# Second layer of a hybrid decoder step: slabs and key groups in another order, and the samples' probabilities turned beside a slab

## The diff under test

It is in layer 1, and where code is shared, layer 0 keeps its old form. TensorE's order becomes q0, q1, q2 with the memory rows beside it, kv1 with the query blocks, group 0 with `value_rows` in its middle, kv0, group 1 with `gates_turned`, qm, group 2 with `key_rows`, mkv0, group 3 with `new_key`, mkv1 with `score_turns` at its steps 10 to 14, then the late rows of the memory. The key groups use banks 0 to 3 and the slabs from kv1 on banks 4 to 7. The plan follows: each set of four `k` units, then two weight units, with no slots named, and `mk` behind mkv. The gates stand in two lots of 64 DMAs, behind `q` 4 and behind `kv` 3. `LF` and `kp` get places of their own, so that the second half of `Qz` is cleared at once. VectorE turns eight key units before it sums the gates, makes the new key's product while group 3 runs, copies it out of its bank, and goes straight on to the softmax; ScalarE's exponential and the copies of the turned probabilities stand ahead of the drain of mkv1.

```diff
-GATES_AFTER = {("kv", 2): (0, 1, 2), ("mem", 0): (3, 4), ("q", 5): (5, 6, 7)}
+GATES_AFTER = {("q", 4): (0, 1, 2, 3), ("kv", 3): (4, 5, 6, 7)}
...
-        u = units("f", [0]) + units("q", range(4)) + units("kv", range(2, 4)) + units("mem", [0])
-        u += units("q", range(4, 6), 1, 0) + units("kv", [0], 1, 5) + units("kv", [1], 1, 2)
-        for x, name in enumerate(("qm", "mkv", "mkv", "mk")):
-            k, n = (2 if x == 2 else 0), (4 if name == "mk" else 1)
-            u += units("k", range(4 * x, 4 * x + 2), 8, 3) + units("k", range(4 * x + 2, 4 * x + 4), 8, 0)
-            u += units(name, [k], n, 5) + units(name, [k + 1], n, 2)
-        u += units("v", range(16), 8, 3) + units("mv", range(2), 4)
+        u = units("f", [0]) + units("q", range(6)) + units("mem", [0]) + units("kv", range(2, 4)) + units("k", range(4), 8)
+        u += units("kv", range(2)) + units("k", range(4, 8), 8) + units("qm", range(2)) + units("k", range(8, 12), 8)
+        u += units("mkv", range(2)) + units("k", range(12, 16), 8) + units("mkv", range(2, 4)) + units("mk", range(2), 4)
+        u += units("v", range(16), 8) + units("mv", range(2), 4)
...
-            return (0, 4)[layer]
+            return 0
...
                 if layer == 1:
-                    pool.wait_ge(S("lf_copied"), 4)
                     pool.memset(a.Qz[1], 0.0).then_inc(S("zeroed"), 1)
...
+            def score_turns(layer, a, j):
+
+                bank = key_banks(layer)
+                if j == 0:
+                    pe.wait_ge(S("s_norm"), 2 * layer + 1)
+                if j < 4:
+                    for pg in range(4):
+                        mm = pe.transpose(B[bank + j][:, pg * P:(pg + 1) * P], a.S[:, (4 * j + pg) * P:(4 * j + pg + 1) * P], ident)
+                else:
+                    if layer == 1:
+                        pe.wait_ge(S("s_turned_copied"), 5 * layer + 1)
+                    bank = bank if layer == 1 else other_banks(layer) + 2
+                    mm = pe.transpose(B[bank][0:NB, 0:P], a.epn, ident)
+                mm.then_inc(S("s_turned"), 1)
...
+                    if group == 1:
+                        pe.wait_ge(S("lf_copied"), 4)
+                    if group == 3:
+                        pe.wait_ge(S("keys_made"), 27)
...
+                    slab(layer, "kv", 1, Xc, T, 4, blocks)
+                    key_products(layer, a, 0, lambda: value_rows(a))
+                    slab(layer, "kv", 0, Xc, T, 4)
+                    key_products(layer, a, 1, lambda: gates_turned(a))
+                    slab(layer, "qm", 0, Xc, T, 4)
+                    key_products(layer, a, 2, lambda: key_rows(a))
+                    slab(layer, "mkv", 0, Ac, SEQ, 4)
+                    key_products(layer, a, 3, lambda: new_key(layer, a).then_inc(S("k_scores"), 1))
+                    slab(layer, "mkv", 1, Ac, SEQ, 4, turned_scores)
+                    late_rows(layer, a)
...
                 slab(layer, "mkv", 0, heads(a.memK, 4, SEQ), SEQ, late)
+                if layer == 1:
+                    score_exp(layer, a)
+                    turned_scores(layer, a)
                 slab(layer, "mkv", 1, heads(a.mvT, 4, SEQ), SEQ, late)
                 act.sem_inc(S("memory_done"), 1)
...
-                    turn_keys(layer, range(4))
+                    turn_keys(layer, range(8))
                     cached_gates(a)
-                    turn_keys(layer, range(4, 16))
+                    turn_keys(layer, range(8, 16))
                     new_keys(layer, a)
```

More of the change, by code:

```diff
@@ L754, in own_rows, with value_rows @@
                     natural(srcs[v], a.nk, t, 0)
[L756 to L764, removed]
+            def value_rows(a):
+                pe.wait_ge(S("slab_copied"), cnt["slab"])
+                for t in range(3):
+                    natural(a.vT, a.nk, t, other_banks(1))
@@ L765, in gates_turned @@
+            def gates_turned(a):
+                pe.wait_ge(S("slab_copied"), cnt["slab"])
+                pe.wait_ge(S("lf_ready"), 3)
+                for j in range(4):
                     for pg in range(4):
-                        mm = pe.transpose(B[6 + j % 2][:, pg * P:(pg + 1) * P], a.LF[:, (4 * j + pg) * P:(4 * j + pg + 1) * P],
-                                          ident)
+                        mm = pe.transpose(B[other_banks(1) + j][:, pg * P:(pg + 1) * P],
+                                          a.LF[:, (4 * j + pg) * P:(4 * j + pg + 1) * P], ident)
@@ L768, in gates_turned, with key_rows, new_key @@
                     mm.then_inc(S("lf_turned"), 1)
+            def key_rows(a):
+                pe.wait_ge(S("slab_copied"), cnt["slab"])
+                for t in range(3):
+                    natural(a.kT, a.nk, t, other_banks(1))
+            def new_key(layer, a):
+                pe.wait_ge(S("slab_copied"), cnt["slab"])
+                pe.wait_ge(S("keys_made"), (9, 26)[layer])
+                return pe.matmul(B[other_banks(layer) + 2][:, 0:1], a.kp, cst("ones")[:, 0:1], start=True, stop=(layer == 1))
@@ L770, in query_blocks @@
             def query_blocks(layer, a):
                 pe.wait_ge(S("natural_copied"), cnt["natural"])
+                pe.wait_ge(S("slab_copied"), cnt["slab"] - 1)
                 new = a.qT.rearrange("p (h t) -> p h t", t=T)[:, :, SEQ:T]
@@ L986, in sample_scores @@
                 pe.wait_ge(S("natural_copied"), cnt["natural"])
-                pe.wait_ge(S("keys_made"), (9, 26)[layer])
-                new = pe.matmul(B[other + 2][:, 0:1], a.kp, cst("ones")[:, 0:1], start=True, stop=(layer == 1))
                 if layer == 0:
-                    new = cached_mask(a)
-                new.then_inc(S("k_scores"), 1)
+                    new_key(layer, a)
+                    cached_mask(a).then_inc(S("k_scores"), 1)
                 base = layer * KM_STEPS
@@ L1020, in sample_scores @@
                 mem_product(NB - 1).then_inc(S("km_scores"), 1)
[L1022 to L1027, removed]
+                if layer == 0:
+                    for j in range(5):
+                        score_turns(layer, a, j)
             def attention(layer, a):
@@ L2188, in sample_softmax @@
                     arrived(dve, 0, "q", 3)
-                dve.wait_ge(S("k_scores"), layer + 1)
+                if layer == 0:
+                    dve.wait_ge(S("k_scores"), 1)
+                    new = B[other + 2][:, 0:1]
+                else:
+                    dve.wait_ge(S("k_scores"), 2)
+                    new = a.st[:, 14:15]
+                    dve.tensor_copy(new, B[other + 2][:, 0:1]).then_inc(S("keys_made"), 1)
+                    dve.wait_ge(S("keys_made"), 27)
+                    left(dve, 1, "k", 15)
                 rows = a.S[:, 0:PAST].rearrange("p (g r j) -> p g r j", r=4, j=32)
```

74 lines of the change are left out of this document (39 added, 35 removed).

## The program it belongs to

```python
def fox_attend(qg, k, v, c_q, c_k, pos_q, pos_k):
    s = jnp.einsum('bqkgd,blkd->bkgql', qg, k).astype(F32) * (HEAD_DIM ** -0.5)
    s = s + c_q.transpose(0, 2, 3, 1)[..., None] - c_k.transpose(0, 2, 3, 1)[..., None, :]
    s = jnp.where(pos_k[None, :] <= pos_q[:, None], s, NEG_INF)
    p = jax.nn.softmax(s, axis=-1).astype(v.dtype)
    return jnp.einsum('bkgql,blkd->bqkgd', p, v)

def mem_attend(qm, mk, mv):
    s = jnp.einsum('bqhd,bmhd->bhqm', qm, mk).astype(F32) * (HEAD_DIM ** -0.5)
    return jnp.einsum('bhqm,bmhd->bqhd', jax.nn.softmax(s, axis=-1), mv)
```

## Baseline

| | us |
|---|---|
| median of 3 runs (2155.51, 2162.24, 2163.68) | 2162.24 |
| the profiled execution | 2156.36 |
| its span from first to last instruction | 2154.3 |
| TensorE busy in the span | 2072.8 |
| VectorE, ScalarE, GpSimd busy | 770.5, 386.2, 8.2 |
| mean DMA rate | 301 GB/s |

### Profiler output for the unedited kernel

How to read it: one execution, slowest core, us unless ns; L and a number is a source line. 1 busy time by engine, 2 the same in 40 slices (tenths; PEclk the granted TensorE clock), 3 DMA queues, 4 the chain that set the end, 5 groups by cost and what they waited for, 6 DMA issues and landing times.

```text
span 2154.3 us, 33966 instructions
## 1 busy us (share of the span) xinstructions
PE 2072.8 (96%) x13432; PEld 1301.5 (60%) x13432; DVE 770.5 (36%) x1268; ACT 386.2 (18%) x932; POOL 8.2 (0%) x11
## 2 busy tenths in 40 slices
PE   8999998899999999999989999899999999999999
PEld 7778886788744435343478867656887344443434
DVE  0239997501662221221320433532027412222223
ACT  1220104410421001010221100333004211010122
POOL 0000000000000000000000000000000000000000
PEclk9999999999999999999999999999999999999999
DMA  9735578784269999999945778899441999999994
GB/s 281 244 118 157 175 258 255 237 322 156 79 264 413 417 431 421 425 427 414 390 129 147 284 274 294 323 387 372 182 156 40 397 426 422 427 416 427 421 428 185
DMA packets 213858, 647.43 MB, mean 301 GB/s; under 512 B 55400, under 2 KB 88953, under 8 KB 184161
## 3 DMA queue, kind: packets, MB, share of 16 engines
q1 hardware_dynamic: 199105, 638.18, 77.0%
q10 hardware_dynamic: 14624, 7.48, 1.4%
HBM read 639.62 MB, written 5.96 MB: 300 GB/s over the span
## 4 chain that ended last, share of the span: by engine, by line
PE 79%; DMA 11%; SPq 6%; issue 2%; DVE 1%; ACT 1%; DVEq 0%
PE bank L728 19%; PE bank L1422 15%; PE bank L1221 11%; PE bank L1469 9%; DMA ring<-in_w_down 6%; PE bank L1483 6%; SPq L421 4%; PE bank L1395 4%; DMA ring<-in_w_up 3%; PE bank L961 2%; PE bank L1093 2%; DMA ring<-in_cache_b_k 1%; PE bank L1305 1%; PE bank L1075 1%; PE bank L848 1%
## 5 line engine op out<-in xcount | busy, mean ns | idle before, releaser
L1422 PE MATMUL bank<-ring,AT 128*64 128x512 f32 x2048 | 457.5, 596 | 11.2 <-DMA ring<-in_w_up 8.1
L728 PE MATMUL bank<-X,ring 128*128 128x264 f32 x1664 | 386.4, 390 | 6.2 <-ACT X L1848 6.2
L728 PEld LDWEIGHTS bank<-X,ring 128*128 128x128 f32 x1664 | 313.2, 191 | 64.0 <-issue 13.3
L1422 PEld LDWEIGHTS bank<-ring,AT 128*64 128x64 f32 x2048 | 144.2, 137 | 285.1 <-issue 278.5
L1595 ACT ACTIVATE arena<-bank 128x512 f32<-128x512 f32 (+9 forms) x307 | 135.1, 478 | 738.1 <-PE bank L728 254.1
L1469 PE MATMUL bank<-ring,arena 128*64 128x512 f32 x1024 | 226.4, 598 | 21.3 <-ACT arena L1595 13.8
L2557 DVE TENSOR_TENSOR X<-bank,X 128x264 f32<-128x264 f32 x256 | 110.7, 433 | 366.6 <-PE bank L1483 364.6
L1221 PE MATMUL bank<-AT,ring 128*128 128x264 f32 x1024 | 232.5, 391 | 0.0
L1221 PEld LDWEIGHTS bank<-AT,ring 128*128 128x128 f32 x1024 | 197.1, 193 | 33.7
L1469 PEld LDWEIGHTS bank<-ring,arena 128*64 128x64 f32 x1024 | 73.3, 138 | 164.1 <-issue 148.6
L2165 DVE STREAM_TRANSPOSE ring<-ring 128x4096 f32<-128x4096 f32 x24 | 106.5, 4442 | 101.3 <-DMA ring<-in_cache_b_k 101.1
(11 more groups left out here) (352 smaller groups left out, 1353.9 us busy)
## 6 DMA issues: line engine op xcount, KB each, us to landing
ring<-in_w_gate SPq DMA_DIRECT2D x64, 2048.0 KB, 16.7
ring<-in_w_up SPq DMA_DIRECT2D x48, 2048.0 KB, 15.5
ring<-in_w_down SPq DMA_DIRECT2D x48, 2048.0 KB, 13.2
ring<-in_w_o SPq DMA_DIRECT2D x16, 2048.0 KB, 13.8
ring<-in_w_up SPq DMA_DIRECT2D x32, 1024.0 KB, 7.7
ring<-in_w_down SPq DMA_DIRECT2D x32, 1024.0 KB, 15.9
ring<-in_cache_b_k SPq DMA_DIRECT2D x128, 256.0 KB, 5.4
ring<-in_cache_b_v SPq DMA_DIRECT2D x128, 256.0 KB, 7.4
```

What stands on the lines that cost most here:

```text
L728: mm = pe.matmul(B[at + f][:, 0:n_tok], u[:, c * 512 + f * P:c * 512 + (f + 1) * P], src[8 * half + c][:, 0:n_tok], start=(half == 0 and c ...
L1422: mm = pe.matmul(B[bank][64 * s:64 * s + 64, :], M.xsT[:, at:at + 64], ring[slots[s][0]][:, c * FE:(c + 1) * FE], start=(half == 0 and c = ...
```

## On the chip

Change in run time: +0.63%.

The changed kernel takes 2176.47 us, the median of 4 runs (2173.02 to 2178.09), against 2161.39 us for the kernel before in 4 runs. The ratio is **1.0063, with a 95% interval from 1.0037 to 1.009**: 15 us slower, where 12.7 was forecast. The profiled execution took 2173.02 us. In the code of the changed kernel the slab is line 725, the group 983, the transposition of a key unit 2203, ScalarE's copy 1620.

What follows compares the result with a forecast made beforehand. TensorE, on 79% of the chain, was taken as the bound, with SP's queue delaying group 0's keys. Terms -0.8 + 12.1 + 1.4 - 4.5 + 4.5 = +12.7 us on 2162.24 gave 2175 us, range 2158 to 2184.

Steps and rivals of the forecast that it cites:

- the hold of SP with a new stall of 8 to 15 us: Second rival: SP held as forecast in front of group 0, +9 to +16 us, 2171 to 2178 us; chance 0.42.
- SP in front of group 0: Before group 0: SP's gates and large loads delay the key pages to 1191.2, while TensorE arrives at 1210.4; stall 12.1 us.
- how SP is held: At loads q5 to kv3: about 4.2 MB go in freely, the last two wait; about 12 us for all four.
- the first (no hold, first key page before 1179): Rival at group 0: SP not held, lots at 0.618 us, no new stall; -0.8 us, 2161 us; chance 0.15.
- The fourth (the stalls between the groups vanish): Rival: all 9.7 us of stalls between key groups and 4 us of dips gone, none at group 0; 2148 us; chance 0.08.
- The stall itself: TensorE in front of group 0: keys ready at 1222.5 after a 31.3 us chain, TensorE there at 1210.4; 12.1 us.
- the stalls between the groups: TensorE in front of groups 1 to 3: stalls of 3.1, 2.3 and 3.5 us, 0.8 us less, clock dips staying.
- the tail: Ahead of the attention: softmax beside the last slab removes both stalls, 2.98 + 1.55 = 4.5 us.
- the drain: Behind the last slab: TensorE now waits for the slab's drain, 1.3 us with the semaphore.
- the padding: Behind the last slab: TensorE waits for ScalarE's copies, stores and padding of the memory queries, 2.1 us more idle.
- the store term: Behind the last slab: ScalarE's third copy of memory keys waits for the stores, 0 to 3 us, taken as 1.1.
- the price of a slow clock: TensorE after a stall: clock dips to 0.50, costing 1.4 us; counted once, behind the new stall at group 0.

Runs made afterwards that it cites:

- Experiment 2: The changed kernel with the gates of samples 5 to 7 (48 of 128 small loads) issued by ScalarE's queue: 2163.81 us, ratio to before 1.0028.
- experiment 1: The changed kernel with layer 1's memory keys' rows in another tile, so ScalarE's third copy need not wait for the stores: 2169.54 us, ratio to before 1.0052.
- experiment 6: The changed kernel with both memory keys' rows in another tile and 48 gate loads on ScalarE's queue: 2154.35 us, ratio to before 0.9964.
- experiments 1 to 6: Variants of the changed kernel: store off the path, gates on ScalarE, large loads split, unused products filling the stall (two runs), first two together; 2154.35 to 2176.34 us.

## Review

### Why the prediction came out as it did

The forecast for the total held: 2175 us forecast, 2176.47 measured, and the likeliest case, the hold of SP with a new stall of 8 to 15 us, is the one that came. The sum hides errors of both signs, though, so how close it came is partly luck.

- **Right: SP in front of group 0.** Forecast were SP through with `kv3` near 1147.5, the first key page at 1191.2 and TensorE at 1210.4. The trace starts layer 1 2.65 us earlier; with that added to its times they were 1144.6, 1190.8 and 1210.8. Experiment 2 shows the cause: take 48 issues off SP and the stall is gone.
- **Wrong inside it: how SP is held.** The prediction let 4.2 MB go in freely, so that the last two of the four loads wait, some 12 us for all four. The trace has three going in at 0.4 to 0.6 us each and only the fourth held, 7.70 us, so the four took 9.3 us. The 2.9 us won there were lost again behind them: from the end of the loads to the first key page it took 46.1 us, not 43.7. The two errors nearly cancel in the 1190.8.
- **Of the rivals**, the first (no hold, first key page before 1179) fell with the 1188.12 of the row. The fourth (the stalls between the groups vanish) fell with 9.58 us of them left.
- **The stall itself was put too large**, 12.1 for 10.24 us, since the first page came 0.4 us earlier, the chain from it to group 0 took 30.3 us and not 31.3, and TensorE came 0.4 us later.
- **Nearly right: the stalls between the groups.** 3.1, 2.3 and 3.5 us were forecast and 3.44, 2.65 and 3.49 came, so 0.1 us were won, not 0.8. Their clock dips did not all stay: groups 1 and 3 ran their halves at full speed.
- **Right: the tail.** Both old stalls went (4.5 us), the drain cost 1.30 of 1.3 us and the padding 2.19 of 2.1. The memory tokens were not late; TensorE turned their first rows at 1149.75 with no wait.
- **Wrong: the store term.** The step took 1.1 us, from the first layer, with 3 us as its upper end. It measured 4.72 us on TensorE, and the stage was 6.8 us shorter without it (experiment 1). The store needed 9.1 us to be seen, not 5.3. The change moves it in among the value loads, and eight pages, 2 MB, were issued from 1389.05 us, right ahead of it; in the prediction these loads were named as what the second layer had not had running, but their effect was not added to the row of the first layer. The Trainium skill, DMA: Bandwidth & Descriptors, section Issuing engines are not separate DMA queues, says that DMAs started by any engine run on the same 16 DMA engines and interleave there. The trace agrees so far: the store, issued by ScalarE at 1392.98, was seen only behind the full stretch that ends near 1399. It doesn't explain the difference, since the engines were just as full beside the first layer's store (share 1.02 from 342 to 347 us), with 128 KB pages in the queue. What was queued ahead is the likely cause of the 9.1 us; it was not tried alone.
- **Wrong: the price of a slow clock.** 1.4 us were taken from the difference of two groups. Behind 10 us of standing still half a group took 2.6 us longer, and the waits behind the last slab, for which no dip was counted, cost some 4 us more.

The same section of the Trainium skill says that the time to initiate a DMA is usually small against the DMA itself. The prediction trusted the trace instead, 0.618 us of SP for each gate load, and for loads of 6 KB experiment 2 shows that to be right: moving 48 issues to another queue was worth 13.3 us of the stage.

Put together: the terms +12.1, +1.4, -0.8, -4.5 and +4.5 became +10.2, +2.6, -0.1, -4.5 and +12 (drain and padding 3.5, store 4.7, slow records about 4), with -2.8 for the old dips in groups 1 and 3: 12.7 us forecast for a stage that grew by 18.1, in a total that grew by 15.1. The gain the change could bring was real, and experiment 6 has it: -5.5 us in the stage and 0.9964 in time, once the two new waits are gone.

### What to carry to other kernels

When work is moved earlier, follow the whole queue that feeds it: here TensorE's order improved by one slab, while the keys still stood behind 128 small issues of 0.6 us on one queue, and a second queue with room solved it. Price a wait for a store or load by what will be running at its new place, not by the same wait elsewhere. And look behind each stall of TensorE for records of the same shape that take longer: behind the 10.24 us they cost 2.6 us more, and behind the waits of 1.30, 2.19 and 4.72 us together about 4.

### What the runs showed of the hardware that was not expected

- A store of 512 KB was seen 9.1 us after its issue, right behind 2 MB of value loads, and 5.3 us after it in the first layer, where the DMA engines were as full (0.98 and 1.02). In the changed kernel some 2 us of the 9.1 passed with a share of 0.09.
- The fourth of four loads of 2 MB held SP for 7.7 us and the next small issue for 5.07; with a lot of gates in place of the fourth load the hold moved onto them (28.25 us for 32, then 19.19 for 32).
- The granted clock fell inside the 10.24 us stall (1.00 from 1208 to 1210 us, 0.50 from 1212 on), was 0.50 for most of the first half of group 0 behind it, and 1.00 throughout when unused products filled the stall.
- The three stalls between the key groups were 9.6 us together in the changed kernel's trace and 6.5 to 8.6 in those of experiments 1 to 6, shortest with gates and store moved (experiment 6). The cause stays open.
